# Unequal shares of the sequence for the eight cores: 278 own tokens on four cores, 234 on the other four

**Trace summary.** The page is one execution under the profiler, slowest core; times in us unless marked ns, Lnnn a source line. Parts: engine busy times, 40 slices in busy tenths (PEclk is TensorE's granted clock), DMA queues, the critical chain, the costliest instruction groups (busy, mean ns, idle before and its releaser), DMA issues.

```text
span 435.2 us, 7086 instructions; the slowest of 8 cores (432.7 to 435.2 us)
## 1 busy us (share of the span) xinstructions
PE 421.5 (97%) x2795; PEld 380.9 (88%) x2795; DVE 342.6 (79%) x536; ACT 287.6 (66%) x442; POOL 36.3 (8%) x46
## 2 busy tenths in 40 slices
PE   7999999999999999999999999999999999999992
PEld 5788676787767778999999999999999999999991
DVE  3783966999969999777999898888889676655544
ACT  3757699995498775476677666666665655545552
POOL 0000613436000100000000000000000000100000
PEclk9999999999999999999999999999999999999997
DMA  7999897039563900143566555555655688971003
GB/s 175 339 305 329 259 321 282 2 88 301 191 151 117 290 1 2 48 146 104 167 196 212 172 168 170 178 187 194 194 183 170 185 245 246 270 204 50 0 2 96
DMA packets 20768, 75.49 MB, mean 173 GB/s; under 512 B 2304, under 2 KB 2432, under 8 KB 20480
## 3 DMA queue, kind: packets, MB, share of 16 engines
q1 hardware_dynamic: 20736, 75.05, 56.3%
HBM read 73.99 MB, written 1.05 MB: 172 GB/s over the span
## 4 chain that ended last, share of the span: by engine, by line
PE 84%; DVE 8%; DMA 3%; ACT 2%; issue 1%; SPq 0%; DVEq 0%
PE ps L482 77%; PE ps L526 5%; DMA opening<-first 3%; DVE S L1165 1%; DVE X L1132 1%; DVE I L1150 1%; PE ps L513 1%; PE ps L719 1%; PE ps L611 1%; DVE out_low L1293 1%; DVE WS L1271 1%; DVE I L1156 1%; DVE I L1143 1%; ACT R L829 0%; DVE OUT L1438 0%
## 5 line engine op out<-in xcount | busy, mean ns | idle before, releaser
L482 PE MATMUL ps<-Uhi,whi 128*128 128x258 f32 (+1 forms) x416 | 118.3, 284 | 0.0
L482 PE MATMUL ps<-Ulo,whi 128*128 128x258 f32 (+1 forms) x416 | 118.3, 284 | 0.0
L482 PE MATMUL ps<-Uhi,wlo 128*128 128x258 f32 (+1 forms) x416 | 117.8, 283 | 0.0
L1075 DVE TENSOR_TENSOR wlo<-raw,whi 128x1024 fp32r<-128x1024 f32 x76 | 90.9, 1221 | 21.7 <-ACT whi L738 21.1
L738 ACT ACTIVATE whi<-raw 128x1024 fp32r<-128x1024 f32 x76 | 79.1, 1052 | 18.6 <-PE ps L482 16.4
L482 PEld LDWEIGHTS ps<-Uhi,wlo 128*128 128x128 f32 x416 | 78.9, 190 | 0.0
L482 PEld LDWEIGHTS ps<-Uhi,whi 128*128 128x128 f32 x416 | 78.8, 189 | 0.1
L482 PEld LDWEIGHTS ps<-Ulo,whi 128*128 128x128 f32 x416 | 78.7, 189 | 0.1
L482 PE MATMUL ps<-Fhi,wlo 128*128 128x256 f32 x192 | 53.8, 280 | 0.0
L482 PE MATMUL ps<-Fhi,whi 128*128 128x256 f32 x192 | 53.6, 279 | 0.0
L482 PE MATMUL ps<-Flo,whi 128*128 128x256 f32 x192 | 53.6, 279 | 0.0
(11 more groups left out here) (164 smaller groups left out, 742.8 us busy)
## 6 DMA issues: line engine op xcount, KB each, us to landing
raw<-panels SPq DMA_DIRECT2D x80, 512.0 KB, 4.5
whole<-panels SPq DMA_DIRECT2D x19, 512.0 KB, 9.8
xraw<-x_chunks SPq DMA_DIRECT2D x12, 512.0 KB, 10.6
opening<-first SPq DMA_DIRECT2D x7, 512.0 KB, 13.2
rows<-x_rows SPq DMA_DIRECT2D x6, 512.0 KB, 17.1
R<-x_rows SPq DMA_DIRECT2D x3, 512.0 KB, 18.7
S<-x_rows SPq DMA_DIRECT2D x3, 512.0 KB, 20.2
xs<-x_own SPq DMA_DIRECT2D x1, 1096.0 KB, 13.8
```

Of the source, the lines that this page charges most:

```text
L482: mm = pe.matmul(out, w, x, start=first and i == 0, stop=last and i == 2)
L1075: v.tensor_tensor(low(n)[:], raw[slot(n)][:], f32(high(n)[:]), ALU.subtract).then_inc(panel_lo, 1)
```

**Old kernel.**

| | before |
|---|---|
| time, median of 3 | 438.53 us |
| time of the profiled execution | 437.32 us |
| span of its slowest core | 435.2 us (all cores 432.7 to 435.2) |
| TensorE busy | 421.5 us, 97% of the span |
| VectorE, ScalarE busy | 342.6 us (79%), 287.6 us (66%) |
| chain that ended last | TensorE 84%, VectorE 8%, DMA 3%, ScalarE 2%, issue 1% |
| granted TensorE clock | mean 0.993 to 0.997 on every core |
| P and G (L595), 64 float32 products | 29.3 us in 128 records |
| gates (L526), 32 float32 products of 512 columns | 28.9 us in 64 records |

**Task.**

```python
u = rms_norm(h, g_mix); z = u @ w_in            # 1024 -> 3 * 512: z_lru, z_gate, z_pool
xc = causal_dwconv(z_lru, w_conv_lru, b_conv_lru)                 # 4 taps
y_lru = rg_lru(xc, ...) * gelu(z_gate)          # two 8-head gate products, then a scan over all tokens
y_pool = multiscale_pool(z_pool, ...)           # causal means over 2, 4, 8, 16 tokens, 4 products of 128 x 128
h = h + concatenate([y_lru, y_pool]) @ w_out    # 1024 -> 1024
up = causal_dwconv(rms_norm(h, g_ffn) @ w_up, ...)                # 1024 -> 2 * 3072, 3 taps
h = h + (gelu(gate) * val) @ w_down             # 3072 -> 1024
h = h + sigmoid(rms_norm(h, g_ple) @ w_ple_gate + b) * (p @ w_ple_proj)
return rms_norm(h, g_final)
```

**Modification.** The cores are split in two groups, with a program for each. Cores 0, 1, 4, 5 take the first 4 x 278 tokens, so that their stream has 3 chunks of 372 columns (1116) and 3 rows' tiles of 124 tokens in each. Cores 2, 3, 6, 7 take the other 4 x 234 tokens, with the stream of 2048 in 4 chunks of 512. Every engine reads the number of its core and branches once; the warm-up of TensorE, the loads of `opening` and `par`, and two constants are ahead of the branch. Row tiles are loaded as 128 rows and used as 124 in the first group; the turn of the norms is a transpose instead of a product. The bias of the convolution is applied in pieces cut where the owners' streams begin. Buffers of both groups share the same memory, `warm` lies elsewhere, and the high and low rings are ahead of the rest.

```diff
+SHAPES = (Shape((0, 1, 4, 5), 278, 372, 3, 3),      # cores, own, chunk, chunks, rows
+          Shape((2, 3, 6, 7), 234, 512, 4, 4))
...
+def pieces_of(shape):
+    stream = shape.chunk * shape.chunks
+    marks = {stream - PREFIX[core] for core in shape.cores}
+    cuts = [sorted({0, shape.chunk} | {x - t * shape.chunk for x in marks if 0 < x - t * shape.chunk < shape.chunk})
+            for t in range(shape.chunks)]
+    return [list(zip(c, c[1:])) for c in cuts]
...
-            steps += [("gates", 1, 0), ("L", 2, 1)] if t == 2 else [("L", 3, 1), ("gates", 2, 0)]
+            steps += ([("gates", t - 1, 0), ("L", t, 1)] if t < chunks - 1 else [("L", t, 1), ("gates", t - 1, 0)])
...
+        def group(number, shape):
+            OWN, CHUNK, CHUNKS, ROWS = shape.own, shape.chunk, shape.chunks, shape.rows
+            RP, LAST = CHUNK // ROWS, CHUNKS - 1
+            WIN = OWN + HALO
+            WINP = WIN + HALO_POOL
...
-                sync.dma_start(row_place(j), x_rows[j * P:(j + 1) * P, :]).then_inc(rows_in[j % (2 * ROWS)], 16)
+                    sync.dma_start(row_place(j), x_rows[j * RP:j * RP + P, :]).then_inc(rows_in[j % ROW_SEMS], 16)
...
-                    mm = pe.matmul(ps[:, stat_bank(t), j * P:(j + 1) * P], row_r[t][:, j:j + 1].broadcast_to([P, P]),
-                                   cols("ident", 0, P), start=True, stop=True)
+                        mm = pe.transpose(ps[:, stat_bank(t), j * RP:(j + 1) * RP],
+                                          row_r[t][0:RP, j:j + 1].broadcast_to([RP, P]), cols("ident", 0, RP)[0:RP, :])
...
+        programs = [group(number, shape) for number, shape in enumerate(SHAPES)]
...
+        def by_core(eng, who, which, arg):
+            with eng.If(who % 4 < 2):
+                programs[0][which](arg)
+            with eng.Else():
+                programs[1][which](arg)
...
+        @block.tensor
+        def _(pe):
+            who = nc.tensor.partition_id()
+            pe.wait_ge(ready, 1)
+            for i in range(WARM):
+                pe.matmul(ps[:, 7, :], warm[:, 0:P], warm[:], start=True, stop=True)
+            by_core(nc.tensor, who, 1, pe)
```

More of the change, by code:

```diff
@@ L11 @@
 from contextlib import ExitStack
+from dataclasses import dataclass
 import concourse.bass as bass
@@ L36 @@
 PLE_TILES = 2
-CHUNK = 512
-CHUNKS = SEQ // CHUNK
 PAIRS = GROUPS // 2
-SEG = OWN
-SEGS = SEQ // SEG
-ROWS = CHUNK // P
 PIECES = DT // 2
-WIN = OWN + HALO
-WINP = WIN + HALO_POOL
-AT_WIN, AT_WINP = CHUNK - WIN, CHUNK - WINP
+@dataclass(frozen=True)
+class Shape:
+    cores: tuple
+    own: int
+    chunk: int
+    chunks: int
+    rows: int
+SHAPES = (Shape((0, 1, 4, 5), 278, 372, 3, 3),
+          Shape((2, 3, 6, 7), 234, 512, 4, 4))
+assert sum(len(s.cores) * s.own for s in SHAPES) == SEQ
+ORDER = [core for s in SHAPES for core in s.cores]
+OWNED = {core: s.own for s in SHAPES for core in s.cores}
+PREFIX = {core: sum(OWNED[c] for c in ORDER[:n + 1]) for n, core in enumerate(ORDER)}
+BEGUN = 8
+ROW_SEMS = 8
+MOST = 512
+OWN_MOST = max(OWNED.values())
+CHUNKS_MOST = max(s.chunks for s in SHAPES)
+def pieces_of(shape):
[4 more added lines that the diff above has]
+    return [list(zip(c, c[1:])) for c in cuts]
+assert all(sum(map(len, pieces_of(s))) <= BEGUN for s in SHAPES)
+assert all(s.chunk % s.rows == 0 and s.chunk // s.rows <= P and s.chunk * s.chunks >= PREFIX[s.cores[-1]] for s in SHAPES)
 PANEL = 1024
@@ L84, with plan @@
 FIRST_LAST = 2
-def plan():
+def plan(chunks):
     steps = []
-    for t in range(CHUNKS):
+    for t in range(chunks):
         if t == 0:
@@ L97, in plan @@
             steps += [("L", t, 0), ("stat", t)]
-            steps += [("gates", 1, 0), ("L", 2, 1)] if t == 2 else [("L", 3, 1), ("gates", 2, 0)]
+            steps += ([("gates", t - 1, 0), ("L", t, 1)] if t < chunks - 1 else [("L", t, 1), ("gates", t - 1, 0)])
             steps += [("L", t, 2), ("gates", t - 1, 1), ("L", t, 3)]
-    steps += [("P", 0), ("gates", CHUNKS - 1, 0)] + [("P", i) for i in range(1, PIECES)] + [("gates", CHUNKS - 1, 1)]
+    steps += [("P", 0), ("gates", chunks - 1, 0)] + [("P", i) for i in range(1, PIECES)] + [("gates", chunks - 1, 1)]
     steps += [("G", i) for i in range(PIECES)]
@@ L191, in build @@
[L191 to L200, removed]
@@ L211, in build @@
[L211 to L222, removed]
@@ L223, in build @@
[L223 to L241, removed]
@@ L270, in build @@
[L270 to L275, removed]
-            [tiny[:, 40 + (i * CHUNKS + t) * ROWS:40 + (i * CHUNKS + t + 1) * ROWS] for t in range(CHUNKS)] for i in range(4))
+        most = OWN_MOST + HALO
+        par = shared("par", [P, NPAR])
+        tiny = shared("tiny", [P, 40 + 4 * CHUNKS_MOST * 4])
@@ L281, in build @@
         first_in = [sem(f"first_in{k}") for k in range(DT)]
-        rows_in = [sem(f"rows_in{i}") for i in range(2 * ROWS)]
+        rows_in = [sem(f"rows_in{i}") for i in range(ROW_SEMS)]
         panel_in = [sem(f"panel_in{i}") for i in range(RAW_RING)]
@@ L312, in build @@
         dve_chain = sem("dve_chain")
-        def col(name, i):
-            return par[:, COLS[name] + i:COLS[name] + i + 1]
-        def cols(name, first, n):
-            return par[:, COLS[name] + first:COLS[name] + first + n]
-        def tap(q, stream, t):
-            return col("ffn", (2 * q + stream) * (FFN_TAPS + 1) + t)
-        def slot(n):
-            return (n - NATIVE) % RAW_RING
-        def ahead(n):
-            return PANELS[n][0] == "pg" and PANELS[n][1] < PG_AHEAD
-        in_ring = [n for n in range(NATIVE, len(PANELS)) if not ahead(n)]
@@ L399, in build @@
+        programs = [group(number, shape) for number, shape in enumerate(SHAPES)]
+        assert SHAPES[0].cores == (0, 1, 4, 5) and SHAPES[1].cores == (2, 3, 6, 7)
+        def by_core(eng, who, which, arg):
[3 more added lines that the diff above has]
+                programs[1][which](arg)
         block = ctx.enter_context(nc.Block())
@@ L479, in products @@
-            def products(out, hi, lo, x_hi, x_lo, first, last):
-                for i, (w, x) in enumerate(((hi, x_hi), (hi, x_lo), (lo, x_hi))):
-                    mm = pe.matmul(out, w, x, start=first and i == 0, stop=last and i == 2)
-                return mm
-            def recurrent(t, m, k):
-                return products(ps[:, bank_of(t, m), :], wl_hi[:, k, m * P:(m + 1) * P], wl_lo[:, k, m * P:(m + 1) * P],
-                                xhi[t % 2][:, k, :], xlo[t % 2][:, k, :], k == 0, k == DT - 1)
@@ L517, in gates @@
-            def gates(t, p):
-                pe.wait_ge(gw_in, 16)
-                pe.wait_ge(xc_ready, PAIRS * t + p + 1)
-                pe.wait_ge(z_ready, PAIRS * (t + 1))
-                if p:
-                    pe.wait_ge(gates_read, PAIRS * t + p)
-                for gate in range(2):
-                    for j in range(2):
-                        w = gate * GROUPS + 2 * p + j
-                        mm = pe.matmul(ps[:, bank_of(t, 2 * gate + j), :], gw[:, w, :], X[t % 2][p][:, j, :],
-                                       start=True, stop=True)
-                step(mm, "gates", t, p)
+            who = nc.tensor.partition_id()
@@ L650, in _ @@
-            for m in PP_LAST:
-                embedding(m)
-            def full(n, bank, xs_hi, xs_lo, tiles, first, last, width, ready_sem=None, ready_from=0):
-                for k in tiles:
-                    if ready_sem is not None:
-                        pe.wait_ge(ready_sem, ready_from + k + 1)
-                    w = slice(k % DT * P, (k % DT + 1) * P)
-                    mm = products(ps[:, bank, 0:width], high(n)[:, w], low(n)[:, w],
-                                  xs_hi(k), xs_lo(k), k == first, k == last)
-                return mm
@@ L767, in row_squares @@
-            def row_squares(t, begin=0, end=ROWS):
-                for j in range(t * ROWS + begin, t * ROWS + end):
-                    act.wait_ge(rows_in[j % (2 * ROWS)], 16 * (j // (2 * ROWS) + 1))
-                    a.activation(row_place(j), row_place(j), ACT.Square,
-                                 accum_out=row_ss[t][:, j % ROWS:j % ROWS + 1]).then_inc(row_squared, 1)
-            def row_roots(t):
-                act.wait_ge(row_squared, (t + 1) * ROWS)
-                a.activation(row_root[t], row_ss[t], ACT.Sqrt, bias=eps_t, scale=1.0 / D).then_inc(row_rooted, 1)
@@ L990, in out_scaled @@
-            def out_scaled(m):
-                act.wait_ge(h_done, m + 1)
-                a.activation(OUT[:, m, :], own(H[:, m, :]), ACT.Copy, scale=col("g_final", m)).then_inc(h_scaled, 1)
-            for m in range(DT):
-                gate_sigmoid(m)
-                if 1 <= m <= TURN:
-                    final_square(m - 1)
-                if TURN <= m < DT - 1:
-                    final_square(m)
-            a.activation(tiny[:, 18:19], eps_t, ACT.Abs_reciprocal_sqrt)
-            out_scaled(DT - 1)
@@ L1047, in _ @@
-            state_copy(LAST - 1, 0)
-            state_copy(LAST - 1, 1)
```

(145 more changed lines are left out.)

1925 lines of the change are left out of this document (1075 added, 850 removed).

**Predicted.** TensorE, busy for 97% of the span, was taken to bound the kernel, the slowest core setting the time. 438.5 - 20.7 + 2 gave about 420 us, or 418 if the slack holds; predicted 418.5, range 413 to 426.

**After the run.** Run time went down by 3.5%.

The changed kernel takes 423.05 us (median of 4 runs, 421.84 to 424.19) against 438.52 us before (437.95 to 438.53, and one run at 479.81): a ratio of 0.965, with a 95% interval of 0.961 to 0.969. The execution that was profiled took 421.84 us, its slowest core 420.0 us.

The account below looks back on a forecast made before the run.

Parts of the forecast that it names:

- the point: Whole kernel: 418.5 us predicted, between about 420 by the sum and 418 if the slack holds; range 413 to 426.
- The price of a column: TensorE's out, up, down and gate products on cores 2, 3, 6, 7: 0.425 ns a column, 19.7 us saved over 2112 products.
- the float32 ones behind: Float32 products behind the out, up, down and gate stages: their narrowing gives about 1 us.
- The start: Reading the core's number and the branch: 1 us added, mostly hidden behind the first transfer.
- Slack that held: Up stage: 1 us added for lost slack, VectorE's work per tile shrinking to an estimated 5.0 us, TensorE's to 5.3.
- The shorter products of P and G: Stretch before out: 2.4 us less on TensorE, counted as nothing because it already waits for Ylo from VectorE.
- Cores 0, 1, 4 and 5 were to end at or just under the others: Short-stream cores: 438.5 + 23 - 54 = 408 us; VectorE's fixed costs in short chunks may add 5 to 8 us.
- The way to a slower kernel: Single-pass products under 256 columns at float32 price: some 600 us more, about 1040 us; slower by over 2% had chance 0.08.
- the full sum: Slowest cores' time: 438.5 - 20.7 + 2 = about 420 us, with both added microseconds counted.

**Why the prediction was right, and where two of its terms were not.**

The direction was right and the time, 423 us, lies inside the range of 413 to 426; the point, 418.5, was 4.5 us too low.

**The main cause.** The kernel got faster since the slowest core has fewer columns of its own. Four cores kept the long stream and gave up 22 of 256 tokens; they set the time and are called critical below. On those four, the up stage and what leads to it (from the last product of out to the first of down) shrank by 11.05 us, down by 3.3, out by 1.6 and the end by 2.25, 18.2 us in all, and 3.0 us were lost ahead of out: 15.2 us of span, 15.5 us of time. That it is the shares and not the rest of the change is shown on another chip: with two programs, number and branch but 256 tokens on every core the kernel took 461.7 us (460.6 before the change), and with the unequal shares (and the programs in the other order, which is worth nothing, as shown below) 447.0, with clocks of 0.91 on the slowest cores of both. The other four, which took 22 more, paid for them by ending L at 76 to 82 us instead of 120, and end 5 to 11 us before the slowest core (409 to 415 us).

**The price of a column was too high.** The forecast took 0.425 ns a column from the products of 512 and 256 columns and used it below 256 too: 9.3 ns for 22 columns, 19.7 us for 2112 products, and 1 us for the float32 ones behind. The trace shows 18.2 us for all of it. The 1344 products of out and up were priced right: they started 121.5 ns apart at 258 columns and 112 at 236, some 9 ns less. The 768 of down and pg were not: 118 ns at 256 columns, 112 at 234, 6 ns less. The two kinds had not cost the same before, and do now. With 22 columns fewer still (214 and 212) both started 112 ns apart as well, and from out to the end these 22 brought 1.4 us where the first 22 had brought 18.2: from 236 columns down to 212 each product costs the same. The rows for weight loads are 0.19 us long and start at the same 112 ns, one for each product, at 214 columns as at 236. That they are what sets the pace fits this, but no run changed them. The Trainium skill, "TensorE: Matmul & The Clock Gate", section "LDWEIGHTS (loading the stationary operand)", puts a load at the number of weight columns over 1.2, 107 ns for 128, whatever the rows; the floor of 112 ns measured here agrees within 5%.

**The start was priced at 1 us and cost about 3.** The forecast counted 1 us for reading the core's number and the branch, "mostly hidden behind the first transfer". That was the step that failed; the critical cores ended L 3.5 us later than before. The reading is hidden only in part: it delayed the first instruction of VectorE from 0.9 to 3.4 us, and with the two programs exchanged, where these cores stand at no jump, their second row tile began 1.6 us later than without number and branch (12.5 against 10.9 us, means of cores 2, 3, 6 and 7 on one chip; 16.1 in the changed kernel). The jump to the second program was not hidden at all. On the cores whose program lies second, VectorE stood for 6.2 and 7.3 us (cores 2 and 6) between the last shared instruction and its first own, while the DMA queues moved four or five packets of instructions; on core 0 it took 0.4 us and there were none. With the two programs exchanged and nothing else, the stall of 7.4 us and the packets were on core 0, and cores 2 and 6 needed 0.4 us. The Trainium skill, "Runtime: NRT & Kernel Launch", section "Instruction fetch mechanics", says that a taken branch to a target outside of the fetched window waits for a DMA fetch; by that rule, these traces agree, with 4.9 to 8.8 us for VectorE on all cores whose program came second, while the first loads fill the queues. On core 6 TensorE was idle for 2.8 us after its warm-up and then ran its first eight products at the lower of its two levels, 1.2 GHz (from the start of the first group of four to that of the third 3.5 us, 1.9 us before; the granted clock was 0.92 as the mean of the first 15 us). Core 2 shows the same low stretch, cores 3 and 7 had 1.00 there. The second tile began 5.3 us later than before, as the mean of the four. L itself took 1.8 us less for that, which left 3.5.

How much of it reaches the end was not measured directly, since only the changed kernel ran at full clock to its end. The same program without number and branch, on four cores at full clock in L, began out at 162.7 us, against 167.35: 4.6 us. On another chip, with a clock of 0.9 on the slowest cores, taking number and branch away won 2.6 us of time (452.4 to 449.85). With 256 tokens everywhere and number, branch and both programs kept, the kernel took 461.7 us against 460.6 before, and at an equal clock its critical cores were slower by an estimated 1.6 to 1.8 us. The same kind of estimate can be made from the 96 spans of the kernel with one program of 234 tokens, where 0.01 of clock goes with 3.3 us and the spans scatter by 1.3 us around that line: the critical cores of the changed kernel lie 3.4 us above it on the first chip (16 spans) and 2.7 on the other (24 spans). The mean clock that goes into this already holds the low stretch at the start, so it can be too little by some 1.3 us on the cores that had one (a clock of 0.91 from 0 to 20 us).

**Why the order of the programs is worth nothing.** The exchange alone left the time where it was (452.9 against 452.4 us). It does take the stall from the critical cores, which began out 2.9 us earlier. But the program that lies first has to get past the other one at its end, and that costs too: from the last product of down to the end of the span the critical cores needed 34.9 us instead of 32.8, with packets of instructions among the last transfers of the output. What reading, branch and second program cost is paid in either order; without all three, out begins 3.8 us earlier and the end is 32.7 us after the last product of down. That the packets are what delays the output at the end fits this, but no run took them apart.

**Slack that held.** A microsecond was added for VectorE in the up stage. It is busy for 38.7 of 40 us now, or 5.2 of the 5.4 us of a tile (5.0 of 5.3 were estimated), and no wait of TensorE shows in that stage: the microsecond was not needed.

**Right as forecast.** The shorter products of P and G were counted as bringing no time, since VectorE ends that stretch: from L's last product to out's first the critical cores took 43.15 us instead of 43.65, and the waits for G and Ylo rose from 1.7 to 4.0 us. Cores 0, 1, 4 and 5 were to end at or just under the others, and do. The way to a slower kernel, float32r products under 256 columns at the price of float32 ones, did not come: 112 ns a product, not two records of 220. (At that price 2112 products would have added some 675 us, not the 600 that the forecast gave.)

In sum: the savings by the pace were 2.5 us too high, the cost of the start 2.5 us too low at the end of L, the slack 1 us too dear, and 0.5 us were gained ahead of out; 419.8 by the full sum becomes 423. The point of 418.5 was lower still, since slack and start might have cost less; the slack did, the start did not. That the errors partly cancelled was luck.

**What to carry to other kernels.**

A slope between two measured widths needn't hold below the narrower: here products of 236 columns and of 212 cost the same, and a share of the work cut smaller than that brings next to nothing on that engine at a given clock. When cores get programs of their own, count some 3 us for reading the number, the branch and the jump, in whichever order the programs lie: the second in the file starts late, the first ends late. Look at each engine's first instruction behind the branch, and at the time from the last operation to the end. Unequal shares pay when a core's fixed part differs by its place, and then the two groups' marks have to be priced apart. And before the spans of two kernels are subtracted, set their clocks side by side: of a difference of 5 us, some 3 went with 0.014 less clock.

**What the runs showed of the hardware that wasn't expected.**

- The clock stayed up with narrower products. On one chip, the kernel with one program and 234 own tokens ran its up stage on core 6 at a granted clock of 0.89 (326 products in 40 us), and with 212 tokens at 1.00 (361 products), and took 420.5 us instead of 444.9. From 20 to 120 us, with the same products of 512 columns, both had about 0.9. On another chip cores 4 and 5 had 0.81 from 200 to 300 us with products of 280 columns and 0.87 with 236. At a granted clock of 1.00 products of 214 and 236 columns start equally far apart (112 ns), so in the stages of those products the narrower ones save next to nothing where the clock is full, and much where it isn't.
- The same kernel took 438.5 us on one chip and 460.6 and 470.9 us on two others, with mean clocks by core down to 0.87. The two dies differed: in one run of the changed kernel cores 2 and 3 had 0.985 and 0.981, cores 4 and 5 had 0.871 and 0.868.
- The late start was nearly made up by the cores with the short stream. On the chip where both orders ran, these four began their second tile 3.1 us later as the second program (14.8 against 11.7 us, means) and ended L only 0.2 us later (80.2 against 80.0 us), at like clocks. What made it up is not shown.
- Getting past the other program at the end costs about 2 us. From the end of VectorE's last operation to the end of the span, cores whose program lay first needed 4.4 to 6.2 us and moved five to seven packets of instructions in the last 9 us; those whose program lay second needed 2.7 to 3.9 us and moved none.
